# Delta rule of a three-block network: raised gates and gate projection moved to the group norm's products, the next keys' shift made early, fillers moved from inside the inverse to its two ends

## Chip, cores, metric

The kernel runs on one core of one Trainium2 chip. The metric is the device time of one execution in microseconds; lower is better. All arithmetic is in fp32; a projection is three matmuls per weight tile (high parts, low part of the input, low part of the weight), all of them with fp32r operands.

## What is computed

The network is three transformer-like blocks on 512 tokens of width 1024. The change touches one part of the second block, the RWKV-7 mixer: 8 heads of width 64, handled as four pairs of heads (128 channels). Cut to what matters:

```
r, k, v = token_shift(x @ w_r, x @ w_k, x @ w_v)          # x_prev mixed in with weight mu
log_decay = -0.6065 * sigmoid(w0 + tanh(w_lo) @ w_up)
a = sigmoid(a0 + a_lo @ a_up);  g = sigmoid(g_lo) @ g_up  # the "raised" gates
kk = normalize(k * k_k);  k = k * (1 + (a - 1) * k_a)
for t in tokens:                                          # the delta rule, per head
    sa = S @ (-kk_t)
    S  = S * w_t + sa (kk_t * a_t)^T + v_t k_t^T
    y_t = S @ r_t
y = group_norm(y) * gn_g + gn_b + sum(r * k * r_k) * v
out = y * g
```

Beside it the stage computes a gate projection of the block, `x @ gate_d`, two tiles of 128 columns for each pair, which only a later stage uses.

## The kernel before

`rwkv` runs four rounds, one for each pair p of heads. The recurrence is done in 8 chunks of 64 tokens: within a chunk the triangular system is inverted by five doubling steps, and a loop over the chunks carries the state. Each engine has its own program, in order; events (`ev.done`, `ev.wait`) and counters join them. Nothing is planned at run time: the order written per engine is the order.

**TensorE in a round:** `lora_up` (three fp32 matmuls, two passes each, raise the gates into banks 0, 4, 6); the projection `beside[p, 0]` (24 matmuls); 15 matmuls of piece 0 of the next pair's r (`ahead`); then a wait for "squared" and `head_ones @ tmp` ("normed", L1154); the other 9; `beside[p, 1]` (24); then the wait for "hats" and `mt_made` (L1165), the start of the inverse. In the inverse the steps i = 0 to 4 have fillers from piece 1 (keys, i = 1 and 2) and piece 2 (values, i = 4), 12 matmuls each (L365, as all projections). Then "ta_made" (L1245), g, h and r products (L1252 to L1267), the state loop (L1278, with three filler matmuls in each of n = 2 to 5), "mixed" (L1298). Last comes the group norm: "meaned" (L1303) needs both gathers, "varied" (L1305) needs "csquared".

**ScalarE:** waits for "stored" of the round before, makes the gates (L1325 to L1327; the first two are sigmoids), loads the exponential's table set (L1328), makes kn and its square (L1330, L1331), the exponentials (L1333 to L1335), the root, copies of gate banks, roundings of weights (`ring.round`), copies of v and ta (L1346, L1347), the inverse's copies (L1351), and at the end the norm's square (L1375), its root (L1377 to L1379) and "affine" (L1381). `ahead.move` (L415) takes a piece out of bank 7, the one bank that all three pieces of a pair share.

**VectorE:** the token shifts (L1405, L1406), scan and difference of the decays (L1414 to L1416), "clamped" (L1419), the hats (L1423 to L1433), masks (L1438 to L1443), updates of the inverse (L1465, L1466), states (L1494), the norm's centring (L1503), "scaled" (L1507), the output (L1509 to L1512, whose last is "stored"). `ring.rest` (L333) makes the low part of a weight, which the products of that weight wait for; it also frees the slot into which SyncE's queue loads the weight after next.

```
making, fetch = {1: (1, 0), 2: (1, 1), 4: (2, 0)}, {0: 0, 2: 1}   # step -> (piece, half); step -> piece moved
```

Of the kernel before, what the change touches and what calls it, by code (L numbers as in the profile page):

```python
# [14 lines left out]
ACT = mybir.ActivationFunctionType  # L15
ALU = mybir.AluOpType
# [6 lines left out]
DT = D // P  # L23
# [3 lines left out]
NC = S // CHUNK  # L27
# [1044 lines left out]
def rwkv(c, st, banks, b, block, x, w_d, up_d, y, lora, keep, kept, spare, gate_d, part_out, pad, following):  # L1072
# [5 lines left out]
    rkv = st.sb("rkv", [P, 3, S])  # L1078
# [16 lines left out]
    beside = {}  # L1095
# [8 lines left out]

    making, fetch = {1: (1, 0), 2: (1, 1), 4: (2, 0)}, {0: 0, 2: 1}
    by_tile = "p (t f) -> p t f"
    heads = [slice(64 * h, 64 * h + 64) for h in range(2)]

    def bank(n):
        return b[n][:, :].rearrange(by_tile, t=TT)  # L1110
# [29 lines left out]
    def _(pe):  # L1140
        def body(p, first, last_round):
            if first:
                ring.products(pe, beside[p, 0], b[2][:, :], x, DT, range(DT))
                pe.wait_ge(landed, 16)
                pe.wait_ge(pre, 3)
            for n, out in enumerate((0, 4, 6)):
                last = pe.matmul(b[out][:, :], up[:, p, n, :], lora[:, 1 if n < 2 else 2, :], start=True, stop=True)
            ev.done(last, "lora_up")
            if not first:
                ring.products(pe, beside[p, 0], b[2][:, :], x, DT, range(DT))  # L1150
            if not last_round:
                ahead.tensor(pe, p + 1, 0, some=range(5))
            ev.wait(pe, "squared", p)
            ev.done(pe.matmul(b[5][:, :], c.tab("head_ones"), tmp[:, :], start=True, stop=True), "normed")  # L1154
            if not last_round:
                ahead.tensor(pe, p + 1, 0, some=range(5, DT))
            ring.products(pe, beside[p, 1], b[3][:, :], x, DT, range(DT))
# [44 lines left out]
            def turn(src, done):  # L1202
# [3 lines left out]
                ev.done(last, done)  # L1206

            for i in range(steps):
                for k in range(2):
# [29 lines left out]
            for k in range(2):  # L1239
                ev.wait(pe, f"updated{k}", p)  # L1240
                for h in range(2):
                    for swap in range(2):
                        for t in (2 * k, 2 * k + 1):
                            for out, r_, rows in ((0, ta, heads[swap]), (1, tnv, heads[1 - swap])):
                                last = pe.matmul(bank(out)[rows, t, heads[h]], inv[rows, h, t, :], r_[rows, t, heads[h]],  # L1245
                                                 start=True, stop=True)
            ev.done(last, "ta_made")
            ev.wait(pe, "ta_here", p)
            for n in range(1, NC - 1):
# [25 lines left out]
            for n in range(1, NC - 1):  # L1275
                ev.wait(pe, "state", p, n - 1)
                at = n % 2 * CHUNK
                ev.done(pe.matmul(b[6][:, at:at + CHUNK], gt[:, n - 1, :], before(n), start=True, stop=True), "grown")  # L1278
                if n <= TT:
                    t = n - 1  # L1280
                    for h in range(2):
                        for m in range(2):
                            rows = heads[m]
                            out = b[2 + m][heads[h], t * CHUNK:(t + 1) * CHUNK]
                            pe.matmul(out, tnv[rows, t, heads[h]], rb[rows, h, t, :], start=t == 0, stop=False, skip_group_check=True)
                            pe.matmul(out, v[rows, t, heads[h]], rk[rows, h, t, :], start=False, stop=False, skip_group_check=True)
                if 2 <= n and not last_round:
                    if n < NC - 2:
                        ahead.tensor(pe, p + 1, 2, some=range(DT // 2 + n - 2, DT // 2 + n - 1))
            ev.wait(pe, "rfolded", p)  # L1290
            for slot in range(1, NC + 1):
                for h in range(2):
# [3 lines left out]
                    if n == NC - 1 and h == 0:  # L1296
                        ev.wait(pe, "state", p)
                    last = pe.matmul(b[2 + n % 2][heads[h], n // 2 * CHUNK:(n // 2 + 1) * CHUNK], before(n)[heads[h], :],  # L1298
                                     rhat[heads[h], n * CHUNK:(n + 1) * CHUNK], start=False, stop=n == NC - 1, skip_group_check=True)
            ev.done(last, "mixed")  # L1300
            ev.wait(pe, "gathered0", p)
            ev.wait(pe, "gathered1", p)
            ev.done(pe.matmul(b[0][:, :], c.tab("head_ones"), kn[:, :], start=True, stop=True), "meaned")  # L1303
            ev.wait(pe, "csquared", p)
            ev.done(pe.matmul(b[1][:, :], c.tab("head_ones"), tmp[:, :], start=True, stop=True), "varied")  # L1305
        each_round(4, body)

    @block.scalar
    def _(act):
# [6 lines left out]
        def gate(p, m):  # L1316
            act.wait_ge(ring.used, beside[p, m] + 1)
            act.activation(part_out[:, bass.ds(2 * p + m, 1), :].rearrange("p o t -> p (o t)"), b[2 + m][:, :],
                           ACT.Copy).then_inc(gate_left, 1)

        def body(p, first, last_round):
            if not first:
                ev.wait(act, "stored", p - 1)
            ev.wait(act, "lora_up", p)
            q.free(act.activation(ld[:, :], b[0][:, :], ACT.Sigmoid, bias=c.col("w0", p)))  # L1325
            q.free(act.activation(aa[:, :], b[4][:, :], ACT.Sigmoid, bias=c.col("a0", p)))
            ev.done(act.activation(gg[:, :], b[6][:, :], ACT.Copy), "gates")  # L1327
            act.preload_act_table_set("natural_log_exp_and_others")  # L1328
            ev.wait(act, "kshifted", p)
            q(act.activation(kn[:, :], rkv[:, 1, :], ACT.Copy, scale=c.col("k_k", p)))  # L1330
            ev.done(act.activation(tmp[:, :], kn[:, :], ACT.Square), "squared")  # L1331
            ev.wait(act, "decays", p)
# [13 lines left out]
            q.free(act.activation(v[:, :, :], bank(4), ACT.Copy))  # L1346
            ev.done(act.activation(ta[:, :, :], bank(5), ACT.Copy), "tcopied")  # L1347
            for i in range(steps):
                for k in range(2):
# [26 lines left out]
            ev.wait(act, "varied", p)  # L1376
            q(act.activation(g[:, :], b[1][:, :], ACT.Copy, scale=1.0 / 64, bias=64e-5))  # L1377
            q(act.activation(g[:, :], g[:, :], ACT.Ln))
# [6 lines left out]
    def _(dve):  # L1385
# [16 lines left out]
        def body(p, first, last_round):  # L1402
            def shift(n, mu, done=None):

                q(dve.tensor_tensor(rkv[:, n, :], pad[:, n, 0:S], pad[:, n, 1:S + 1], ALU.subtract))  # L1405
                last = dve.scalar_tensor_tensor(rkv[:, n, :], rkv[:, n, :], c.col(mu, p), pad[:, n, 1:S + 1], ALU.mult, ALU.add)  # L1406
                if done:
                    ev.done(last, done)
                else:
                    q.free(last)  # L1410
            ahead.landed(dve, p)
            shift(1, "k_mu", "kshifted")
            ev.wait(dve, "gates", p)
# [4 lines left out]
            ev.wait(dve, "normed", p)  # L1418
            ev.done(dve.tensor_scalar(tmp[:, :], b[5][:, :], 1e-24, None, ALU.max), "clamped")  # L1419
            shift(2, "v_mu")  # L1420
# [13 lines left out]
            if first:  # L1434
                dve.wait_ge(stowed, 16)
            for k in range(2):
                ev.wait(dve, "mt_made", p, k)
# [17 lines left out]
            for i in range(steps):  # L1455
                if i < steps - 1:
                    for k in range(2):
                        ev.done(dve.tensor_tensor(of(k, level[(i + 1) % 2]), of(k, mt), wide(f"level{i + 2}"), ALU.mult), f"level{k}")
                if i == 0 or not last_round and i in (1, 2, 4):
                    ring.rest(dve, beside[p, 0] + (3, 4, 5, None, 6)[i])  # L1460
# [41 lines left out]
            ev.wait(dve, "meaned", p)  # L1502
            ev.done(dve.scalar_tensor_tensor(kn[:, :], b[0][:, :], -1.0 / 64, kn[:, :], ALU.mult, ALU.add), "centred")  # L1503
            if not last_round:
                ring.rest(dve, beside[p, 0] + 7)
            ev.wait(dve, "croot", p)
# [2398 lines left out]
```

## Time and profile before

| | us |
|---|---|
| median of 3 runs | 3850.16 (3848.69 to 3851.2) |
| the profiled execution's own time | 3850.42 |
| its span, first to last instruction | 3848.6 |
| TensorE busy | 3682.0 |
| the delta rule's rounds in it | about 1463 to 1742 |

A row of the timeline gives start and length in microseconds from the span's start; matmuls are pipelined, so that one may start before the one ahead of it has ended. "Idle before" is time in which the engine had no instruction at work, with the instruction that released it. PEclk is the granted clock as a share of full speed.

### The profile page before, as it was taken

The page shows a single profiled execution, that of the slowest core. Times are in us where ns is not written, and L with a number is a line of the kernel's source. Part 1 is how long each engine was busy: PE and PEld are TensorE (multiplying, and loading weights), DVE is VectorE, ACT ScalarE, POOL GpSimd, SP SyncE. Part 2 cuts the span into 40 slices and gives each one's busy share as a digit, 9 for nine tenths or more (in the row PEclk, how much of TensorE's full clock was granted, in tenths as well). Part 3 has the DMA queues.
Part 4 walks back from the last instruction along what each step waited for, and adds up shares of the span by engine and source line. Part 5 has one row for each costly group of instructions (what it writes and reads, how often), then busy time and mean ns, then how long its engine had stood idle before and what let it go on. Part 6 is the DMA issues. An engine that isn't in the chain of part 4 may idle for free. (4 is left out here: it accounts for less than half of the span.)

```text
span 3848.6 us, 48163 instructions
## 1 busy us (share of the span) xinstructions
PE 3682.0 (96%) x19804; PEld 2997.7 (78%) x19804; DVE 1795.6 (47%) x2768; ACT 1326.5 (34%) x2153; POOL 1036.8 (27%) x540
## 2 busy tenths in 40 slices
PE   8999999999999988988999999999999999999998
PEld 7887777887788867777777777888788888787886
DVE  4334664333643345664434545772333462334663
ACT  3222563323322233433333333333343332444332
POOL 0000225553000000003445544554444444331000
PEclk9999999999999999999999999999999999999999
DMA  4333112222233322011212222223322222211222
GB/s 149 98 96 92 44 39 72 80 82 73 74 104 99 98 62 91 30 38 51 65 63 73 83 88 95 97 96 98 103 88 88 97 95 99 66 56 50 99 99 82
DMA packets 90090, 312.50 MB, mean 81 GB/s; under 512 B 10384, under 2 KB 11152, under 8 KB 89616
## 3 DMA queue, kind: packets, MB, share of 16 engines
q1 hardware_dynamic: 89872, 309.43, 25.1%
q8 instruction: 157, 2.57, 0.3%
q14 instruction: 61, 0.50, 0.0%
HBM read 305.16 MB, written 4.19 MB: 80 GB/s over the span
## 5 line engine op out<-in xcount | busy, mean ns | idle before, releaser
L333 POOL TENSOR_TENSOR w_lo<-w_raw,w_hi 128x1024 fp32r<-128x1024 f32 (+1 forms) x353 | 853.8, 2419 | 568.2 <-ACT w_hi L327 546.9
L365 PE MATMUL s_acc<-xn_hi,w_hi 128*128 128x512 f32 x1824 | 717.3, 393 | 36.7 <-DVE xn_lo L1837 16.1
L365 PE MATMUL s_acc<-xn_lo,w_hi 128*128 128x512 f32 x1824 | 712.9, 391 | 0.0
L365 PE MATMUL s_acc<-xn_hi,w_lo 128*128 128x512 f32 x1824 | 712.4, 391 | 0.0
L327 ACT ACTIVATE w_hi<-w_raw 128x1024 fp32r<-128x1024 f32 (+2 forms) x421 | 434.5, 1033 | 599.8 <-PE s_acc L365 500.5
L352 POOL CAST w_hi<-w_raw 128x1024 fp32r<-128x1024 f32 (+1 forms) x167 | 177.7, 1064 | 1475.2 <-DVE w_lo L333 781.9
L333 DVE TENSOR_TENSOR w_lo<-w_raw,w_hi 128x1024 fp32r<-128x1024 f32 (+1 forms) x235 | 283.3, 1206 | 366.3 <-ACT w_hi L327 365.5
L365 PEld LDWEIGHTS s_acc<-xn_hi,w_hi 128*128 128x128 f32 x1824 | 344.3, 189 | 113.6 <-DVE xn_lo L1837 17.7
L365 PEld LDWEIGHTS s_acc<-xn_lo,w_hi 128*128 128x128 f32 x1824 | 344.6, 189 | 72.1 <-issue 1.2
L365 PEld LDWEIGHTS s_acc<-xn_hi,w_lo 128*128 128x128 f32 x1824 | 344.3, 189 | 72.1
L365 PE MATMUL s_acc<-hidden_hi,w_hi 128*128 128x512 f32 x784 | 305.0, 389 | 0.0
L365 PE MATMUL s_acc<-hidden_lo,w_hi 128*128 128x512 f32 x784 | 305.0, 389 | 0.0
L365 PE MATMUL s_acc<-hidden_hi,w_lo 128*128 128x512 f32 x784 | 305.0, 389 | 0.0
L365 PE MATMUL rw_b<-xn_hi,w_hi 128*128 128x512 f32 x600 | 252.8, 421 | 2.8 <-DVE part L2458 1.8
L365 PE MATMUL rw_b<-xn_lo,w_hi 128*128 128x512 f32 x600 | 238.1, 397 | 0.0
L365 PE MATMUL rw_b<-xn_hi,w_lo 128*128 128x512 f32 x600 | 237.5, 396 | 0.0
L365 PEld LDWEIGHTS s_acc<-hidden_hi,w_hi 128*128 128x128 f32 x784 | 147.1, 188 | 30.6
L365 PEld LDWEIGHTS s_acc<-hidden_hi,w_lo 128*128 128x128 f32 x784 | 147.1, 188 | 30.5
L365 PEld LDWEIGHTS s_acc<-hidden_lo,w_hi 128*128 128x128 f32 x784 | 147.1, 188 | 30.5
L1872 DVE TENSOR_TENSOR x<-x,s_acc 128x512 f32<-128x512 f32 x48 | 33.0, 688 | 279.1 <-PE s_acc L365 279.1
L365 PE MATMUL hg_b<-xn_hi,w_hi 128*128 128x512 f32 x352 | 143.3, 407 | 12.8 <-ACT gates_h L2445 5.2
L365 PEld LDWEIGHTS rw_b<-xn_hi,w_hi 128*128 128x128 f32 x600 | 115.8, 193 | 32.7 <-issue 6.4
(642 smaller groups left out, 6151.4 us busy)
## 6 DMA issues: line engine op xcount, KB each, us to landing
w_raw<-in_f_up SPq DMA_DIRECT2D x132, 512.0 KB, 3.7
w_raw<-in_mg_w SPq DMA_DIRECT2D x64, 512.0 KB, 3.6
w_raw<-in_g_up SPq DMA_DIRECT2D x64, 512.0 KB, 3.5
w_raw<-in_f_down SPq DMA_DIRECT2D x48, 512.0 KB, 3.6
w_raw<-in_hg_w SPq DMA_DIRECT2D x32, 512.0 KB, 3.8
w_raw<-in_g_down SPq DMA_DIRECT2D x32, 512.0 KB, 3.5
w_raw<-in_fox_w SPq DMA_DIRECT2D x24, 512.0 KB, 3.6
w_raw<-in_f_down SPq DMA_DIRECT2D x24, 384.0 KB, 3.1
```

The lines of the kernel that those rows point to most:

```text
L327: act.activation(hi, raw, ACT.Copy).then_inc(self.rounded, 1)
L333: eng.tensor_tensor(lo, raw, value, ALU.subtract).then_inc(self.parted, 1)
L352: pool.tensor_copy(hi, raw).then_inc(self.rounded, 1)
L365: last = pe.matmul(out, w[:, slot, tile_cols(k)], v[:, k0 + k, :], start=start and k == 0 and n == 0, stop=stop and k == kt - 1 and n == 2)
L1872: made = dve.tensor_tensor(x[:, t, :], x[:, t, :], self.acc(t), ALU.add)
```

## The change

On TensorE the next pair's `lora_up` stands between "mixed" and "meaned"; half of the next `beside[p + 1, 0]` stands between "meaned" and "varied" and half behind "varied"; these three are then no longer at the start of the next round, and piece 0 is all behind "normed". ScalarE makes kn and its square ahead of the gates. VectorE shifts the next keys behind "centred". The first filler of the inverse stands ahead of its first step (piece 0 is moved out of bank 7 ahead of it, and the weight's low part is made right behind the hats), step 1 has none, and two of the four fillers of the state loop stand behind "ta_made". Banks are renumbered to suit.

```diff
-    making, fetch = {1: (1, 0), 2: (1, 1), 4: (2, 0)}, {0: 0, 2: 1}
+    making, fetch = {2: (1, 1), 4: (2, 0)}, {2: 1}
...
-            if not first:
-                ring.products(pe, beside[p, 0], b[2][:, :], x, DT, range(DT))
+        def body(p, first, last_round):
+            if first:
+                ring.products(pe, beside[p, 0], b[5][:, :], x, DT, range(DT))
+                pe.wait_ge(landed, 16)
+                pe.wait_ge(pre, 3)
+                lora_up(p)
+            ev.wait(pe, "squared", p)
+            ev.done(pe.matmul(b[1][:, :], c.tab("head_ones"), tmp[:, :], start=True, stop=True), "normed")
             if not last_round:
-                ahead.tensor(pe, p + 1, 0, some=range(5))
-            ev.wait(pe, "squared", p)
-            ev.done(pe.matmul(b[5][:, :], c.tab("head_ones"), tmp[:, :], start=True, stop=True), "normed")
-            if not last_round:
-                ahead.tensor(pe, p + 1, 0, some=range(5, DT))
+                ahead.tensor(pe, p + 1, 0)
...
+            if not last_round:
+                ahead.tensor(pe, p + 1, 1, some=range(DT // 2))
             for i in range(steps):
...
             ev.done(last, "ta_made")
+            if not last_round:
+                ahead.tensor(pe, p + 1, 2, some=range(DT // 2, DT // 2 + 2))
...
-                if 2 <= n and not last_round:
-                    if n < NC - 2:
-                        ahead.tensor(pe, p + 1, 2, some=range(DT // 2 + n - 2, DT // 2 + n - 1))
+                if n in (4, 5) and not last_round:
+                    ahead.tensor(pe, p + 1, 2, some=range(DT // 2 + n - 2, DT // 2 + n - 1))
...
             ev.done(last, "mixed")
+            if not last_round:
+                lora_up(p + 1)
             ev.wait(pe, "gathered0", p)
             ev.wait(pe, "gathered1", p)
-            ev.done(pe.matmul(b[0][:, :], c.tab("head_ones"), kn[:, :], start=True, stop=True), "meaned")
+            ev.done(pe.matmul(b[2][:, :], c.tab("head_ones"), kn[:, :], start=True, stop=True), "meaned")
+            if not last_round:
+                ring.products(pe, beside[p + 1, 0], b[5][:, :], x, DT, range(DT // 2))
             ev.wait(pe, "csquared", p)
-            ev.done(pe.matmul(b[1][:, :], c.tab("head_ones"), tmp[:, :], start=True, stop=True), "varied")
+            ev.done(pe.matmul(b[3][:, :], c.tab("head_ones"), tmp[:, :], start=True, stop=True), "varied")
+            if not last_round:
+                ring.products(pe, beside[p + 1, 0], b[5][:, :], x, DT, range(DT // 2, DT))
...
                 ev.wait(act, "stored", p - 1)
+            ev.wait(act, "kshifted", p)
+            q(act.activation(kn[:, :], rkv[:, 1, :], ACT.Copy, scale=c.col("k_k", p)))
+            ev.done(act.activation(tmp[:, :], kn[:, :], ACT.Square), "squared")
             ev.wait(act, "lora_up", p)
...
             act.preload_act_table_set("natural_log_exp_and_others")
-            ev.wait(act, "kshifted", p)
-            q(act.activation(kn[:, :], rkv[:, 1, :], ACT.Copy, scale=c.col("k_k", p)))
-            ev.done(act.activation(tmp[:, :], kn[:, :], ACT.Square), "squared")
...
             ev.done(act.activation(ta[:, :, :], bank(5), ACT.Copy), "tcopied")
+            if not last_round:
+                ahead.move(act, p + 1, 0)
...
-            shift(1, "k_mu", "kshifted")
+            if first:
+                shift(1, "k_mu", "kshifted")
...
+            ring.rest(dve, beside[p, 0] + 3)
             for k in range(2):
                 ev.wait(dve, "mt_made", p, k)
...
-                if i == 0 or not last_round and i in (1, 2, 4):
+                if not last_round and i in (1, 2, 4):
...
             if not last_round:
+                ahead.landed(dve, p + 1, 1)
+                shift(1, "k_mu", "kshifted", p + 1)
                 ring.rest(dve, beside[p, 0] + 7)
```

## Rows read from the trace of the kernel before

**Rows 1.** The page, part 1: busy time, share of the span, count.
```profile
PE 3682.0 (96%) x19804; PEld 2997.7 (78%) x19804; DVE 1795.6 (47%) x2768; ACT 1326.5 (34%) x2153; POOL 1036.8 (27%) x540
```

**Rows 2.** Windows view, one round: length, busy time by engine, clock.
```profile
1559.20:1631.00 71.80, 65.85 (x1070) 52.52 (x1070) 43.97 (x85) 26.57 (x45) 0.00 (x0) 0.98 0.12 38
```

**Rows 3.** Waits view of PE, delta rule's stage: total, times, longest.
```profile
PE rw_b L1174 <- DVE rw_inv L1443: 7.0, 8, 1.6
```

**Rows 4.** Timeline of PE, first boundary: start, length, instructions, [wait <- releaser].
```profile
1531.97 0.92 PE L1298 MATMUL rw_b<-rw_rhat,rw_state 64*64 64x64 f32 x24
1533.70 1.10 PE L1303 MATMUL rw_b<-rw_kn,table 128*128 128x512 f32 x2 [0.82 <-ACT rw_kn L1372]
1536.24 2.07 PE L1305 MATMUL rw_b<-rw_tmp,table 128*128 128x512 f32 x2 [1.45 <-ACT rw_tmp L1375]
...
1559.24 0.34 PE L1165 MATMUL rw_b<-rw_ahat,rw_bhat 64*64 64x64 f32 x8 [0.42 <-DVE rw_tmp L1433]
```

**Rows 5.** Timeline of ACT, first boundary.
```profile
1538.35 0.60 ACT L1377 ACTIVATE rw_g<-rw_b 128x512 f32<-128x512 f32 x1 [2.16 <-PE rw_b L1305]
...
1541.87 1.28 ACT L1325 ACT_TABLE_LOAD   x1
1544.53 0.69 ACT L1325 ACTIVATE rw_ld<-rw_b,column 128x512 f32<-128x512 f32 x1 [1.38 <-DVE y_lo L1512]
...
1546.31 1.28 ACT L1328 ACT_TABLE_LOAD   x1
...
1548.36 0.63 ACT L1331 ACTIVATE rw_tmp<-rw_kn 128x512 f32<-128x512 f32 x1
```

**Rows 6.** Timeline of DVE, first boundary.
```profile
1540.31 0.69 DVE L1507 TENSOR_TENSOR rw_kn<-rw_kn,rw_g 128x512 f32<-128x512 f32 x1 [3.65 <-ACT rw_g L1379]
...
1543.80 0.69 DVE L1512 TENSOR_TENSOR y_lo<-rw_kn,y_hi 128x512 fp32r<-128x512 f32 x1
...
1546.32 0.43 DVE L1414 TENSOR_SCALAR rw_ld<-rw_ld 128x512 f32<-128x512 f32 x1 [0.44 <-ACT rw_gg L1327]
...
1549.37 0.75 DVE L1406 SCALAR_TENSOR_TENSOR rw_rkv<-rw_rkv,column,rw_pad 128x512 f32<-128x512 f32 x1
1551.34 0.69 DVE L1419 TENSOR_SCALAR rw_tmp<-rw_b 128x512 f32<-128x512 f32 x1 [1.21 <-PE rw_b L1154]
...
1558.44 0.74 DVE L1433 SCALAR_TENSOR_TENSOR rw_tmp<-rw_rkv,column 128x512 f32<-128x512 f32 x1
```

**Rows 7.** Timelines of DVE and PE, last boundary.
```profile
1687.59 0.69 DVE L1512 TENSOR_TENSOR y_lo<-rw_kn,y_hi 128x512 fp32r<-128x512 f32 x1
...
1702.55 0.34 PE L1165 MATMUL rw_b<-rw_ahat,rw_bhat 64*64 64x64 f32 x8 [1.47 <-DVE rw_tmp L1433]
```

**Rows 8.** Timelines of PE and DVE, first round.
```profile
1469.25 2.81 PE L1147 MATMUL rw_b<-low,rw_up 128*128 128x512 f32 x6 [0.44 <-ACT low L1313]
...
1471.95 0.75 DVE L1406 SCALAR_TENSOR_TENSOR rw_rkv<-rw_rkv,column,rw_pad 128x512 f32<-128x512 f32 x1
...
1477.77 0.69 DVE L1419 TENSOR_SCALAR rw_tmp<-rw_b 128x512 f32<-128x512 f32 x1
```

**Rows 9.** Timelines of ACT and PE, second round's inverse.
```profile
1562.86 0.59 ACT L1347 ACTIVATE rw_ta<-rw_b 128x512 f32<-128x512 f32 x1
...
1569.59 0.50 PE L365 MATMUL rw_b<-xn_hi,w_hi 128*128 128x512 f32 x1
...
1572.54 0.68 PE L1174 MATMUL rw_b<-rw_part,rw_inv 64*64 64x64 f32 x16
```

**Rows 10.** Timeline of PE, first round's state loop.
```profile
1522.83 0.58 PE L1252 MATMUL rw_b<-rw_bt,rw_ta 64*64 64x64 f32 x24 [0.70 <-ACT rw_ta L1367]
...
1525.22 0.41 PE L1278 MATMUL rw_b<-rw_ht,rw_gt 128*128 128x64 f32 x2 [0.37 <-DVE rw_ht L1484]
...
1526.07 0.43 PE L1278 MATMUL rw_b<-rw_state,rw_gt 128*128 128x64 f32 x2
...
1527.65 0.33 PE L1278 MATMUL rw_b<-rw_state,rw_gt 128*128 128x64 f32 x2
```

More of the change, by code:

```diff
@@ L1140, in _, with lora_up @@
     def _(pe):
-        def body(p, first, last_round):
-            if first:
-                ring.products(pe, beside[p, 0], b[2][:, :], x, DT, range(DT))
-                pe.wait_ge(landed, 16)
-                pe.wait_ge(pre, 3)
+        def lora_up(p):
             for n, out in enumerate((0, 4, 6)):
@@ L1148, in body @@
             ev.done(last, "lora_up")
-            if not first:
-                ring.products(pe, beside[p, 0], b[2][:, :], x, DT, range(DT))
-            if not last_round:
-                ahead.tensor(pe, p + 1, 0, some=range(5))
-            ev.wait(pe, "squared", p)
-            ev.done(pe.matmul(b[5][:, :], c.tab("head_ones"), tmp[:, :], start=True, stop=True), "normed")
-            if not last_round:
-                ahead.tensor(pe, p + 1, 0, some=range(5, DT))
+        def body(p, first, last_round):
[6 more added lines that the diff above has]
+            ev.done(pe.matmul(b[1][:, :], c.tab("head_ones"), tmp[:, :], start=True, stop=True), "normed")
+            if not last_round:
+                ahead.tensor(pe, p + 1, 0)
             ring.products(pe, beside[p, 1], b[3][:, :], x, DT, range(DT))
@@ L1317, in gate @@
             act.wait_ge(ring.used, beside[p, m] + 1)
-            act.activation(part_out[:, bass.ds(2 * p + m, 1), :].rearrange("p o t -> p (o t)"), b[2 + m][:, :],
+            act.activation(part_out[:, bass.ds(2 * p + m, 1), :].rearrange("p o t -> p (o t)"), b[5 - 2 * m][:, :],
                            ACT.Copy).then_inc(gate_left, 1)
@@ L1376, in body @@
             ev.wait(act, "varied", p)
-            q(act.activation(g[:, :], b[1][:, :], ACT.Copy, scale=1.0 / 64, bias=64e-5))
+            q(act.activation(g[:, :], b[3][:, :], ACT.Copy, scale=1.0 / 64, bias=64e-5))
             q(act.activation(g[:, :], g[:, :], ACT.Ln))
@@ L1402, in body, with shift @@
         def body(p, first, last_round):
-            def shift(n, mu, done=None):
+            def shift(n, mu, done=None, p=p):
                 q(dve.tensor_tensor(rkv[:, n, :], pad[:, n, 0:S], pad[:, n, 1:S + 1], ALU.subtract))
@@ L1418, in body @@
             ev.wait(dve, "normed", p)
-            ev.done(dve.tensor_scalar(tmp[:, :], b[5][:, :], 1e-24, None, ALU.max), "clamped")
+            ev.done(dve.tensor_scalar(tmp[:, :], b[1][:, :], 1e-24, None, ALU.max), "clamped")
             shift(2, "v_mu")
@@ L1502, in body @@
             ev.wait(dve, "meaned", p)
-            ev.done(dve.scalar_tensor_tensor(kn[:, :], b[0][:, :], -1.0 / 64, kn[:, :], ALU.mult, ALU.add), "centred")
+            ev.done(dve.scalar_tensor_tensor(kn[:, :], b[2][:, :], -1.0 / 64, kn[:, :], ALU.mult, ALU.add), "centred")
             if not last_round:
+                ahead.landed(dve, p + 1, 1)
+                shift(1, "k_mu", "kshifted", p + 1)
                 ring.rest(dve, beside[p, 0] + 7)
```

## The prediction

> **What bounds the kernel now.** I read the page first: TensorE (PE) is busy 96% of the span, VectorE (DVE) 47%, ScalarE (ACT) 34% [rows 1]. A kernel like that gains only where PE idles, so I cut out the delta rule's stage and took one of its rounds by the windows view: 71.8 us long, PE busy 65.85, granted clock 0.98 of full [rows 2]. The waits view of the four rounds has as its largest entry the wait of the inverse's first blocks for DVE, 7.0 us in 8 waits [rows 3]. What remains are the waits at a round's end, which the PE timeline shows: "meaned" is waited for 0.82 us, "varied" 1.45, and then varied's two passes take 2.07 us where meaned's, of the same shape, take 1.10: the granted clock there is the lower of the two levels, 1.2 GHz instead of 2.4, after a stretch in which PE mostly waited [rows 4].
>
> The reader is to see one more thing in the same rows. The round's first products, "mt_made" (L1165), start at 1559.24 after a wait of 0.42 us for DVE's L1433, the last elementwise operation of the front; in the last round that wait is 1.47 us [rows 4, 7]. PE's queue has just run out when L1433 ends. So from the end of "mixed" (1532.89) to mt_made (1559.24) there are two chains of nearly one length: PE's 72 products and small matmuls, and the elementwise chain norm, "stored", gates, decays, shifts, hats. Both must become shorter for a gain. The ACT and DVE timelines tell how the second is made up [rows 5, 6].
>
> **Part 1: raised gates and gate projection around the norm's products.** PE's work is only reordered. In the old order the raised gates (six passes) and 39 products lay between varied and "normed", under the chain croot, scaled, affine, stored, gates, squared. In the new order lora_up stands before meaned, 12 products between meaned and varied, 12 after varied, and normed waits for "squared" with nothing else ahead of it.
>
> - lora_up takes 2.81 us at full clock [rows 8], about 2.7 until the next matmul may start. It fits into a gap of 0.82. Meaned starts at about 1532.7 + 2.7 = 1535.4 instead of 1533.70.
> - Meaned holds PE for 0.9, twelve products for 2.95 (1569.59 to 1572.54 in [rows 9]), so varied starts at 1539.2 instead of 1536.24, though "csquared" (1536.2 before, now 1.7 later) would have let it start at 1537.9.
> - PE has not waited, so I take varied at 1.10 and not 2.07. It ends at 1540.3 instead of 1538.31: **+1.9 us** on the chain at each of three boundaries. Bounds: +1.0 (lora_up wholly under the gather) to +2.9 (varied stays at half clock).
>
> Everything from L1377 to "stored" then moves by that much. DVE's early shift of the next keys and its w_lo fit before L1507: they are 1.4 and 1.2 us, and DVE stands idle there for 3.65 us now with its w_lo done [rows 6]; without that hole they would cost 1.4.
>
> **Part 2: ACT's order.** Before, the load of the sigmoid's table runs at 1541.87, while ACT waits for stored; the sigmoid starts at 1544.53, right when L1512 ends (1543.80 + 0.69), and the gates end at 1546.3, 1.8 us after stored [rows 5, 6]. Now the two operations for "squared" (L1330 and L1331) come first after stored, 1.40 us together (from the load's end at 1547.59 to 1548.36 + 0.63). They need no table change, as they run among exponentials now. The table load stands directly ahead of the instruction that needs it, hence behind the square. It costs 1.28 [rows 5]. Gates end at stored + 1.4 + 1.3 + 1.8 = 4.5, which is 2.7 later.
>
> DVE is in order and has given away the key shift, which covered 1.4 us of that wait. From gates on: L1414 to the end of the shift of r is 3.72 (1546.32 to about 1550.04). Clamped would start at stored + 8.25; now it starts at 6.85 (1551.34 - 1544.49), because normed comes late. From clamped to the end of L1433 all is back to back, 7.84 [rows 6]. Mt_made comes at stored + 16.15 instead of 14.75: **+1.4**. At the last boundary it is 1702.55 - 1688.28 = 14.27 now [rows 7]: **+1.9**. The unknown is the load's place: from 0 (still hidden) to 1.3; I take 1.3, since its start in [rows 5] is the end of the instruction before it in program order. With 0, PE decides: normed at stored + 1.5, then 1.8 to 2.1 at half clock, then 48 products (4 x 2.95 = 11.8) give 15.3, hence +0.5, +0.5 and +1.0.
>
> The Trainium skill (ScalarE: Activation LUTs, What ACT_TABLE_LOAD costs) gives 1.28 us for the load and 1.38 us more of drain, 2.66 for every switch. The trace agrees with the load and shows no drain between it and L1330. By the page the three boundaries would cost 4.1 us more, 3864.
>
> PE's wait for squared is the new stall: the second twelve products end at 1539.2 + 0.9 + 2.95 = 1543.05, squared comes at 1544.5 + 1.9 + 1.4 = 1547.8, so 4.7 us. Queued behind it are normed and 48 products, and the clock will be low at first. By the 15.3 above they end about 0.9 us ahead of hats, so I charge nothing for them.
>
> **First round.** Here gates are also behind the square: the key shift ends at 1472.7, squared comes at 1474.1, gates at 1475.8, and clamped 3.7 later at 1479.5 instead of 1477.77 [rows 8]: **+1.8**. No table load, the sigmoid's table is in place.
>
> **Part 3: fillers of the inverse.** The first half of piece 1 now precedes the inverse's first blocks. It writes b7, which holds piece 0 until ACT moves it, and ACT moves it after the copies of v and ta. L1347 starts at 1562.86, and one copy (0.5) later the move takes 0.6: PE may start at 1563.97 [rows 9]. PE's last matmul ahead of it is issued at 1562.3, so it waits about 1.65 there, where the blocks' two waits come to 1.75 a round now (7.0 over four) [rows 3]: the filler covers next to nothing of that stall. 2.95 of filler later the blocks run without waiting, and step 1 loses its filler. Net gain 0.3 per round. DVE's w_lo before the masks costs 0.4 ahead of the blocks; in rounds 0 to 2 the filler hides it, in the last round there is none: **+0.4**.
>
> Six products after "ta_made" cover the wait of 0.70 and cost 0.7 beyond it. Two steps of the state loop lose their filler: 1526.07 to 1527.65 is 1.58 with one, and without one the state's own latency holds it at 0.85 (1525.22 to 1526.07) [rows 10]; the two save 1.36. Net 0.65 per round. Together parts of three rounds: 3 x 0.95 = **-2.8**. Bounds: 0 to -5 (the whole of the inverse's waits gone).
>
> SP's queue: load order and slots are unchanged, and only the first w_lo of a round comes earlier. No transfer is late.
>
> **Sum.** 3 x 1.9 + 1.4 + 1.4 + 1.9 + 1.8 + 0.4 - 2.8 = +9.8 us. The profiled execution took 3850.42 (span 3848.6), 0.26 over the median of the runs: 3860.
>
> **The rivals.**
>
> *The load stays hidden.* If the table's load still runs under stored, the boundaries cost 0.5, 0.5 and 1.0 in part 2: +7.4, 3857.6; with part 1 at its lower bound too, 3854. For it: it is hidden now. Against: two operations will stand ahead of it.
>
> *PE is cold in the inverse.* PE idles about 1 us ahead of mt_made and then 1.65 ahead of the filler. If that lowers the clock as at a boundary, blocks and fillers run at half speed for a while: 0.97 us for a pair of passes like varied's [rows 4], and up to twice that if it lasts as long again: 1 to 2 per round, 3863 to 3866. The same kind of waits (0.42, then 1.75 in two) is there already, and the round of [rows 2] kept 0.98 of the clock, the boundary included.
>
> *The drain.* If ACT stands still after each load for as long as the load itself, three switches behind the square cost 1.28 more each: 3864. In [rows 5] the instruction after a load follows at once. (The page's rule above is of this kind.)
>
> *Faster: PE is the bound.* If the elementwise chain had slack, filling 0.82 + 1.45 and saving 0.97 of half clock at three boundaries gives 9.7, and with part 3 the time is 3838. It decides only if the way from mixed to mt_made falls from 26.35 us to PE's own work, about 22 (72 products at 0.23, lora_up 2.7, three pairs of passes at 0.9), where I get 29.6. Both waits for L1433 [rows 4, 7] speak against it.
>
> **How the numbers follow.** A measurement here can tell 0.2%, 7.7 us. The sum as worked out, 3858 to 3863: 0.50 (0.03 of it under 0.2%). Load hidden: 0.22, 0.17 of it within 0.2%. Cold inverse: 0.12. Drain: 0.04. PE bound, in whole or part: 0.12, of which 0.02 within 0.2%. Slower 0.47 + 0.05 + 0.12 + 0.04 = 0.68; same 0.22; faster 0.10. The range takes in all but the faster rival and the edges: 3853 to 3865.
>
> **What would show it.** In the new profile: L1303's counterpart without a wait and about 1.7 us later after mixed; varied at 1.1 us; normed with a wait of 4 to 5 us for the square and about 2 us long; a table load between square and sigmoid; DVE without idle from gates to hats; mt_made's wait for L1433's counterpart near 1 us; the new filler waiting 1.6 us for pad's copy. Wrong I would be if the table load came before stored, or if mt_made followed the products without a wait.

## The result, and the profile after

The changed kernel takes **3865.18 us** (median of 5 runs, 3861.87 to 3868.31) against 3851.20 for the kernel before on the same chip (5 runs, 3848.69 to 3854.69): a ratio of 1.0036, 95% interval 1.0021 to 1.0051. It is slower, as forecast, but by 14.0 us where the sum gave 9.8, and 0.18 us outside the range. On which side of the range's edge it falls is luck: the five runs spread over 6.4 us. What has to be accounted for is 14.0 instead of 9.8. The profiled execution took 3868.31, span 3866.4.

The page says only that the same TensorE work (19804 instructions) fills a longer span; 7.5 us more of it is busy time, beside a mean granted clock of 0.979 where it was 0.982 [rows 1]:

```profile
PE 3689.5 (95%) x19804; PEld 3003.9 (78%) x19804; DVE 1794.9 (46%) x2768; ACT 1325.2 (34%) x2153; POOL 1036.4 (27%) x540
```

The PE waits of the stage, largest first (releaser, total us, times, longest), answer [rows 3]. The 7.0 us of the inverse's first blocks have shrunk to 1.8, as the new filler covers them in three rounds. In their place stand the wait of "normed" for the square, 4 times up to 4.9, and one of 6.7 for the hats:

```profile
PE rw_b L1154 <- ACT rw_tmp L1335: 16.8, 4, 4.9
...
PE rw_b L1165 <- DVE rw_tmp L1445: 6.7, 1, 6.7
...
PE rw_b L365 <- ACT rw_pad L415: 5.0, 3, 1.7
...
PE rw_b L1174 <- DVE rw_inv L1456: 1.8, 2, 1.6
```

The first boundary on PE, beside [rows 4]: end of mixed, lora_up, meaned, varied, normed, the last product ahead of the inverse, mt_made, the new filler.

```profile
1532.58 0.91 PE L1301 MATMUL rw_b<-rw_rhat,rw_state 64*64 64x64 f32 x24
1533.43 2.84 PE L1144 MATMUL rw_b<-low,rw_up 128*128 128x512 f32 x6
1536.11 1.02 PE L1308 MATMUL rw_b<-rw_kn,table 128*128 128x512 f32 x2
...
1539.70 1.02 PE L1312 MATMUL rw_b<-rw_tmp,table 128*128 128x512 f32 x2
...
1548.37 2.07 PE L1154 MATMUL rw_b<-rw_tmp,table 128*128 128x512 f32 x2 [4.88 <-ACT rw_tmp L1335]
1549.45 1.42 PE L365 MATMUL rw_b<-xn_hi,w_hi 128*128 128x512 f32 x1
...
1562.61 0.39 PE L365 MATMUL rw_b<-xn_hi,w_lo 128*128 128x512 f32 x1
1563.11 0.34 PE L1165 MATMUL rw_b<-rw_ahat,rw_bhat 64*64 64x64 f32 x8
...
1567.98 0.50 PE L365 MATMUL rw_b<-xn_hi,w_hi 128*128 128x512 f32 x1 [1.67 <-ACT rw_pad L415]
```

Both waits of the norm are gone, yet varied starts 6.21 us after the end of mixed (1539.70 - 1533.49), where it was 3.35 before. Varied is back at full clock (1.02 against 2.07) and so ends only 1.81 us later than before (7.23 against 5.42). The half clock has moved behind the wait for the square: normed takes 2.07, the product behind it 1.42, and the next ones 0.63 each until 1553.65, where they take 0.39 from then on. ACT at the same boundary, beside [rows 5]:

```profile
1546.93 0.72 ACT L1334 ACTIVATE rw_kn<-rw_rkv,column 128x512 f32<-128x512 f32 x1 [2.68 <-DVE y_lo L1527]
1547.68 0.63 ACT L1335 ACTIVATE rw_tmp<-rw_kn 128x512 f32<-128x512 f32 x1
1548.33 1.28 ACT L1337 ACT_TABLE_LOAD   x1
1549.62 0.69 ACT L1337 ACTIVATE rw_ld<-rw_b,column 128x512 f32<-128x512 f32 x1
...
1551.40 1.28 ACT L1340 ACT_TABLE_LOAD   x1
```

ACT waited 2.68 us for stored with no table load under it. The load comes behind the square, and DVE, beside [rows 6], stands idle for 4.59 us until the gates, where it was 0.44:

```profile
1546.20 0.69 DVE L1527 TENSOR_TENSOR y_lo<-rw_kn,y_hi 128x512 fp32r<-128x512 f32 x1
...
1551.48 0.43 DVE L1426 TENSOR_SCALAR rw_ld<-rw_ld 128x512 f32<-128x512 f32 x1 [4.59 <-ACT rw_gg L1339]
...
1562.31 0.74 DVE L1445 SCALAR_TENSOR_TENSOR rw_tmp<-rw_rkv,column 128x512 f32<-128x512 f32 x1
```

From stored (1546.89) to the end of the hats (1563.05) it is 16.16 us. PE's last product ends at 1563.00: both chains end together, and nearly so in the first round (hats 1488.08, products 1488.58) and at the second boundary (1637.47, 1637.76).

The stage is cut at two marks, the start of mixed's last matmul and that of mt_made (read from the PE timelines of each kernel, in us; each row is one profiled execution). "Stage" is from the first gate product to the last mixed. It grew by 13.1 us, beside the 14.0 of the medians. The two profiled executions lie 17.8 apart in span: the other 4.7 are code before and behind the stage that was not changed. What follows the stage varied from 2109 to 2118 us between the profiled executions of all kernels, which is why the runs below are compared by stage as well as by median.

| kernel | stage | first front | mixed to mt_made, 3 boundaries | mt_made to mixed, 4 rounds |
|---|---|---|---|---|
| before | 273.7 | 22.56 | 26.58, 26.47, 26.10 | 46.98, 45.37, 45.37, 34.24 |
| after | 286.8 | 24.66 | 29.83, 30.01, 29.82 | 44.77, 44.57, 44.73, 38.41 |
| last round's low part late | 283.1 | 24.63 | 29.83, 29.96, 29.84 | 44.84, 44.53, 44.75, 34.76 |
| table load early | 285.6 | 24.62 | 30.01, 28.53, 28.43 | 44.75, 44.88, 44.70, 39.72 |
| norm's products clear | 282.2 | 24.61 | 27.09, 27.09, 27.09 | 44.71, 46.07, 45.81, 39.72 |
| fillers alone | 267.9 | 22.54 | 24.97, 24.97, 25.01 | 44.47, 44.41, 45.96, 35.58 |
| wait for square covered | 291.3 | 24.28 | 29.82, 29.82, 29.82 | 46.15, 46.09, 47.05, 38.22 |
| raised decay first | 281.0 | 24.59 | 30.01, 28.53, 25.14 | 44.74, 44.76, 44.73, 38.53 |
| combined | 262.1 | 21.32 | 23.27, 23.28, 23.26 | 45.96, 44.59, 44.60, 35.78 |

The three boundaries, the first three rounds' inverses and the first front came out within 1.3 us each of what the sum said. The last round did not: 38.41 instead of 34.24, where 0.4 had been charged. Differences of 1 to 1.5 us in one round say little by themselves: with the fillers alone the last round, whose instructions are those of the kernel before, takes 35.58 instead of 34.24, at a granted clock of 0.95 instead of 1.00.

### The profile page after: what moved, and what is told of

It reads as the page before. It is cut to its first block and busy times, and to the rows that moved or that the text cites. A ratio compares the mean times of both kernels' runs of the same rounds, so it can differ in the third digit from the quotient of the medians.

```text
span 3866.4 us, 48166 instructions
## 1 busy us (share of the span) xinstructions
PE 3689.5 (95%) x19804; PEld 3003.9 (78%) x19804; DVE 1794.9 (46%) x2768; ACT 1325.2 (34%) x2153; POOL 1036.4 (27%) x540
## 3 DMA queue, kind: packets, MB, share of 16 engines
q8 instruction: 157, 2.57, 0.3%
## 5 line engine op out<-in xcount | busy, mean ns | idle before, releaser
L333 POOL TENSOR_TENSOR w_lo<-w_raw,w_hi 128x1024 fp32r<-128x1024 f32 (+1 forms) x353 | 853.0, 2417 | 569.6 <-ACT w_hi L327 548.9
L352 POOL CAST w_hi<-w_raw 128x1024 fp32r<-128x1024 f32 (+1 forms) x167 | 178.1, 1066 | 1492.5 <-DVE w_lo L333 784.2
L333 DVE TENSOR_TENSOR w_lo<-w_raw,w_hi 128x1024 fp32r<-128x1024 f32 (+1 forms) x235 | 283.3, 1206 | 366.5 <-ACT w_hi L327 365.7
```

Of the source, the lines that this page charges most:

```text
L333: eng.tensor_tensor(lo, raw, value, ALU.subtract).then_inc(self.parted, 1)
L352: pool.tensor_copy(hi, raw).then_inc(self.rounded, 1)
```

## The experiments

The kernel before had a median of 3850.09 beside the first four and 3851.32 beside the last three.

**The last round's low part late.** The changed kernel, with DVE's `w_lo` of the last round back in step 0 of its inverse.

```diff
-            ring.rest(dve, beside[p, 0] + 3)
+            if not last_round:
+                ring.rest(dve, beside[p, 0] + 3)
...
-                if not last_round and i in (1, 2, 4):
+                if last_round and i == 0 or not last_round and i in (1, 2, 4):
```

> The changed kernel, with the last round's first weight low part made inside the inverse's step 0 again, as before the change (rounds 0 to 2 keep the early one). Collision theory: the early low part in the last round lets GpSimd start its own low part just when VectorE makes the masks that the inverse waits for; one mask took 2.56 us instead of 0.42. Without it the last round is 2.1 us shorter, and 0.4 more because the low part no longer stands ahead of the masks: 2.5 us off the changed kernel, about 11.5 us over the kernel before. Rival, that the half clock of TensorE is all of the last round's excess of 4.2 us: no difference, about 14 us over the kernel before.

Measured: 3860.28 us (ratio 1.0028, 1.0017 to 1.0038), 4.9 below the changed kernel's median; the last round 34.76, so 3.65 less where 2.5 was expected. The rival, no difference, falls. Why is seen in the changed kernel on POOL and DVE. The next stage's program on POOL begins with a wait for the last low part of this stage (`pool.wait_ge(c.ring.parted, c.ring.first_part)`, L3238). So POOL's cast and low part of a weight of the next stage (L352, L333) are released by DVE's `w_lo` of the last round, and moving that `w_lo` moved them too, into the masks that the inverse waits for:

```profile
1712.09 1.22 DVE L333 TENSOR_TENSOR w_lo<-w_raw,w_hi 128x1024 fp32r<-128x1024 f32 x1
...
1714.22 0.47 DVE L1453 TENSOR_TENSOR rw_inv<-rw_mt,table 128x256 f32<-128x256 f32 x1
1714.62 2.56 DVE L1454 TENSOR_TENSOR rw_level_a<-rw_mt,table 128x256 f32<-128x256 f32 x1
1717.10 0.41 DVE L1455 TENSOR_TENSOR rw_tri<-table,rw_tri 128x256 f32<-128x256 f32 x1
```

POOL at the same time:

```profile
1713.38 1.04 POOL L352 CAST w_hi<-w_raw 128x1024 fp32r<-128x1024 f32 x1 [784.17 <-DVE w_lo L333]
1714.50 2.40 POOL L333 TENSOR_TENSOR w_lo<-w_raw,w_hi 128x1024 fp32r<-128x1024 f32 x1
```

One mask takes 2.56 us, the mask behind it 0.41 again, and the long one ends just after POOL's operation does. In the experiment POOL comes later, and the same mask takes 0.42:

```profile
1715.01 0.42 DVE L1455 TENSOR_TENSOR rw_level_a<-rw_mt,table 128x256 f32<-128x256 f32 x1
...
1719.66 1.21 DVE L333 TENSOR_TENSOR w_lo<-w_raw,w_hi 128x1024 fp32r<-128x1024 f32 x1
```

Its POOL:

```profile
1722.06 2.36 POOL L333 TENSOR_TENSOR w_lo<-w_raw,w_hi 128x1024 fp32r<-128x1024 f32 x1
```

The Trainium skill (GPSIMD Engine Reference, Specifications) says that GpSimd shares its SBUF interfaces with VectorE and that a VectorE instruction with two SBUF inputs can contend for them; both operations here have two, and the trace agrees, with 2.56 against 0.42. In the experiment POOL's operation still meets a pair of DVE's on two tiles, later in the inverse, as it does in the kernel before (1712.66, 1.81 for two instead of 0.76); an operation beside it that reads a bank and one tile keeps its 0.41:

```profile
1722.39 0.41 DVE L1480 TENSOR_TENSOR rw_inv<-rw_inv,rw_b 128x256 f32<-128x256 f32 x1
...
1723.33 1.72 DVE L1472 TENSOR_TENSOR rw_level_a<-rw_mt,table 128x256 f32<-128x256 f32 x2
```

All nine traces bear it out. In the five kernels that make the last round's `w_lo` ahead of the masks, that mask takes 2.56 or 2.57 us and the last round 38.2 to 39.7; in the four others the mask takes 0.42 and the last round 34.2 to 35.8. PE's side of it, in the changed kernel: mt_made, the transposes behind the delayed blocks, and a group of the inverse that serves as a mark:

```profile
1712.23 0.49 PE L1165 MATMUL rw_b<-rw_ahat,rw_bhat 64*64 64x64 f32 x8 [6.67 <-DVE rw_tmp L1445]
...
1720.99 1.07 PE L1205 MATMUL rw_b<-table,rw_bhat 128*128 128x128 f32 x4
...
1724.56 0.57 PE L1174 MATMUL rw_b<-rw_inv,rw_part 64*64 64x64 f32 x14
```

In the experiment:

```profile
1712.68 0.49 PE L1165 MATMUL rw_b<-rw_ahat,rw_bhat 64*64 64x64 f32 x8 [6.65 <-DVE rw_tmp L1445]
...
1719.33 0.65 PE L1205 MATMUL rw_b<-table,rw_bhat 128*128 128x128 f32 x4
...
1721.37 0.57 PE L1174 MATMUL rw_b<-rw_inv,rw_part 64*64 64x64 f32 x13
```

**The table load early.** `preload` of the sigmoid's table ahead of the wait for stored.

```diff
             if not first:
+                act.preload_act_table_set("sigmoid_and_others")
                 ev.wait(act, "stored", p - 1)
```

> The changed kernel, with the sigmoid's table loaded right behind affine, under the wait for stored, instead of between the square and the sigmoid. Elementwise-chain theory: gates come 1.3 us earlier at each boundary; at the first two TensorE's 48 products end only 0.1 us ahead of the hats now, so almost nothing is gained there, at the last, where 24 products end 6.7 us early, 1.3: 1.5 us off the changed kernel, about 12.5 over the kernel before. Rival, that the table load is the greater part of the loss: 1.3 at each of three boundaries or more, 4 us off, about 10 over the kernel before.

Measured: 3861.31 (ratio 1.0031, 1.0018 to 1.0044). The load lies under the wait again, and the boundaries change by +0.2, -1.5 and -1.4. The median is 3.9 below the changed kernel's, the rival's number, and the stage is 1.2 shorter (the boundaries 2.7 less, the last round 1.3 more at a lower clock), near the theory's 1.5: the totals don't tell the two apart, the boundaries do. The load's price is seen clean at the third, where PE has nothing of a next pair to do: 1.39. At the first, the hats end at 1557.81 and mt_made starts at 1559.45, behind the last product: PE is what ends last, and nothing is gained, as the theory said and the rival did not. At the second, where the theory expected nothing either, both end together (1632.70, 1632.93), and PE's share of the gain comes from the clock, 0.93 in the stretch 1608 to 1632 where the changed kernel had 0.86 (the stretch lies inside that boundary in both). ACT at the first boundary:

```profile
1540.46 1.28 ACT L1332 ACT_TABLE_LOAD   x1
...
1543.12 0.72 ACT L1335 ACTIVATE rw_kn<-rw_rkv,column 128x512 f32<-128x512 f32 x1 [1.37 <-DVE y_lo L1528]
```

**The norm's products clear.** lora_up and all 24 gate products stand behind varied.

```diff
-            if not last_round:
-                lora_up(p + 1)
             ev.wait(pe, "gathered0", p)
...
-            if not last_round:
-                ring.products(pe, beside[p + 1, 0], b[5][:, :], x, DT, range(DT // 2))
...
-                ring.products(pe, beside[p + 1, 0], b[5][:, :], x, DT, range(DT // 2, DT))
+                lora_up(p + 1)
+                ring.products(pe, beside[p + 1, 0], b[5][:, :], x, DT, range(DT))
```

> The changed kernel, with the raised gates and all 24 products of the gate projection behind varied, so that nothing of the next round stands between mixed and varied. Elementwise-chain theory: meaned and varied start when their operands are there, croot comes 1.9 us earlier at each of three boundaries, although TensorE now waits for the gather and the square and varied runs at half clock again: 5.7 us off the changed kernel, about 8.3 over the kernel before. Rival, that TensorE's idle time sets the rounds: 2.3 us of waits and 1 of half clock come back at each boundary and 4.7 of the wait for squared go, so 1.4 off at two boundaries and nothing at the last, about 11 over.

Measured: 3856.30 (ratio 1.0020, 1.0011 to 1.0030), 8.9 below the changed kernel's median and 4.6 by stage. Each boundary is 2.7 to 2.9 shorter, the last too, where the rival gave nothing, and more than the 1.9 charged. PE waits 0.82 and 1.45 again, exactly as in [rows 4], and this time varied is at full clock after them:

```profile
1530.27 1.10 PE L1306 MATMUL rw_b<-rw_kn,table 128*128 128x512 f32 x2 [0.82 <-ACT rw_kn L1380]
...
1532.81 1.12 PE L1308 MATMUL rw_b<-rw_tmp,table 128*128 128x512 f32 x2 [1.45 <-ACT rw_tmp L1383]
```

So 1.9 was the price against a kernel whose varied ran at half clock; against a clean norm the work put ahead of varied costs 2.76 (it ends 7.23 against 4.47 after mixed). Part is given back: two inverses are 1.1 to 1.5 us longer, and the last round 1.3.

**Fillers alone.** The kernel before with part 3 only: fillers at the inverse's ends, two of the state loop's moved behind "ta_made", the piece moved earlier, the last round's `w_lo` where it was.

```diff
-    making, fetch = {1: (1, 0), 2: (1, 1), 4: (2, 0)}, {0: 0, 2: 1}
+    making, fetch = {2: (1, 1), 4: (2, 0)}, {2: 1}
...
+            if not last_round:
+                ahead.tensor(pe, p + 1, 1, some=range(DT // 2))
             for i in range(steps):
```

> The kernel before with only the fillers moved from inside the inverse to its ends (piece 0 moved out ahead of step 0, the weight's low part early in rounds 0 to 2 but not in the last); the round's front as before. My sum's third part: 0.95 us off in each of three rounds, 2.8 us faster than the kernel before. Rival, that the wait for bank 7 and the state's latency eat it: no difference. If the inverse's waits went wholly: 5 us faster.

Measured: 3843.56 (ratio 0.9985, 0.9976 to 0.9994): this part alone is a gain, of 6.5 us where 2.8 was expected, but most of it is not the fillers' own. By stage it is 5.8. The four rounds change by -2.51, -0.96, +0.59 and +1.34. Only the second is at full clock in both kernels, and there the gain is 0.96, against 0.95 charged; in the first the kernel before has a stretch at half clock (mean granted clock of the round 0.96), in the third this one (0.96). The boundaries shorten by 1.1 to 1.6 each, 4.2 in all, though no instruction of them was changed: the granted clock no longer falls at varied, which takes 1.13 after the same wait.

```profile
1532.61 1.13 PE L1308 MATMUL rw_b<-rw_tmp,table 128*128 128x512 f32 x2 [1.45 <-ACT rw_tmp L1380]
```

**The wait for the square covered.** 15 products of piece 0 ahead of normed, as in the kernel before.

```diff
+            if not last_round:
+                ahead.tensor(pe, p + 1, 0, some=range(5))
             ev.wait(pe, "squared", p)
...
-                ahead.tensor(pe, p + 1, 0)
+                ahead.tensor(pe, p + 1, 0, some=range(5, DT))
```

> The changed kernel, with 15 products of piece 0 ahead of normed again, so that TensorE's new wait of 4.7 us for the square is filled with 3.4 us of work. Elementwise-chain theory: TensorE is done with its products earlier and waits for the hats instead; mixed to mt_made stays at 29.6 to 29.8 us (29.83, 30.01, 29.82 in the changed kernel), and the time stays within 1 us of the changed kernel's. Rival, that TensorE's idle time sets the rounds: 3.4 us less at two boundaries and in the first round 1.5, 8 us off the changed kernel.

Measured: 3869.82 (ratio 1.0054, 1.0041 to 1.0067), 4.6 above the changed kernel's median and 4.5 by stage, where a difference within 1 was expected. Mixed to mt_made stays at 29.82, as expected: PE's largest new wait was no cause of the loss, and the rival, 8 us off, falls. The time goes to the next wait instead, for the hats, 21.2 us in four. What was not expected is that the three inverses after it are 1.4 to 2.3 us longer, at a granted clock of 0.93 to 0.96 where the changed kernel has 1.00:

```profile
PE rw_b L1167 <- DVE rw_tmp L1447: 21.2, 4, 6.1
PE rw_b L1156 <- ACT rw_tmp L1337: 7.9, 3, 4.9
```

**The raised decay first.** ACT makes the first sigmoid (with its load) ahead of the wait for stored; DVE waits for it alone until "decays", and for the gates after that.

```diff
+            ev.wait(act, "lora_up", p)
+            ev.done(act.activation(ld[:, :], b[0][:, :], ACT.Sigmoid, bias=c.col("w0", p)), "raised")
             if not first:
                 ev.wait(act, "stored", p - 1)
...
-            ev.wait(act, "lora_up", p)
-            q.free(act.activation(ld[:, :], b[0][:, :], ACT.Sigmoid, bias=c.col("w0", p)))
...
-            ev.wait(dve, "gates", p)
+            ev.wait(dve, "raised", p)
             q(dve.tensor_scalar(ld[:, :], ld[:, :], -DECAY_SCALE, None, ALU.mult))
...
             ev.wait(dve, "decays", p)
+            ev.wait(dve, "gates", p)
```

> The changed kernel, with the decay's sigmoid (whose tile is free by then) and its table load ahead of the wait for stored, and VectorE's decays waiting for that sigmoid alone; the other two gates come behind the square and are waited for where they are read. Elementwise-chain theory: the hats come 4.5 us earlier after stored; at the first two boundaries TensorE, with its wait for the square, half clock and 48 products, is then the later one and holds mt_made where it is, at the last boundary all 4.5 are gained: 4.5 us off the changed kernel in all. Rival, that the late gates cost little: under 2 us. If nothing held TensorE: 13 us.

Measured: 3860.42 (ratio 1.0024, 1.0015 to 1.0033), 4.8 below the changed kernel's median where 4.5 was expected; boundaries +0.2, -1.5, -4.7. At the last, where PE has no products of a next pair to do, the whole saving of the elementwise chain arrives; at the first two PE's products end last (at the second, hats at 1631.36 and mt_made at 1634.82), so PE's own limit there is 30.0 or 28.5, the same two numbers as with the table load early, at a granted clock of 0.86 (1535 to 1560) and 0.93 (1608 to 1632).

**Combined.** The late `w_lo`, the decay first, lora_up between meaned and varied, all gate products behind varied, and 9 products of piece 0 ahead of normed. The lines of the late `w_lo` and of the decay are those shown above.

```diff
+            if not last_round:
+                ahead.tensor(pe, p + 1, 0, some=range(3))
             ev.wait(pe, "squared", p)
...
-            if not last_round:
-                lora_up(p + 1)
...
             ev.done(pe.matmul(b[2][:, :], c.tab("head_ones"), kn[:, :], start=True, stop=True), "meaned")
             if not last_round:
-                ring.products(pe, beside[p + 1, 0], b[5][:, :], x, DT, range(DT // 2))
+                lora_up(p + 1)
             ev.wait(pe, "csquared", p)
...
-                ring.products(pe, beside[p + 1, 0], b[5][:, :], x, DT, range(DT // 2, DT))
+                ring.products(pe, beside[p + 1, 0], b[5][:, :], x, DT, range(DT))
```

> Both chains shortened: the early decay sigmoid of the run before; the raised gates between meaned and varied; the gate projection behind varied and 9 products of piece 0 ahead of normed; the fillers at the inverse's ends; the last round's low part in step 0. Elementwise-chain theory: varied ends about where it did in the kernel before (4.65 us after mixed and at full clock, instead of 3.6 and half), stored 6.2 later, the hats 11.65 after that: mixed to mt_made 23.6 us instead of 26.5, TensorE's work ends at the same moment; the first round's front 1.1 shorter, the inverse and the state loop 0.8 to 0.95 a round: 11 us faster than the kernel before, about 0.3%. Rival, that the clock's half-speed stretches decide and fall where they will: 6 us, as with the fillers alone.

Measured: **3835.33** (5 runs, 3834.14 to 3839.40; ratio 0.9963, 0.9950 to 0.9977), faster than both kernels. It is 16.0 below the median of the kernel before where 11 was expected; the stage is 11.6 shorter, and the other 3.5 us between the profiled executions lie in code that was not changed. A boundary takes 23.27 us (23.6 expected), where PE's own work had been put at about 22. At the first, PE's view:

```profile
1528.54 0.92 PE L1303 MATMUL rw_b<-rw_rhat,rw_state 64*64 64x64 f32 x24
1530.28 1.10 PE L1308 MATMUL rw_b<-rw_kn,table 128*128 128x512 f32 x2 [0.82 <-ACT rw_kn L1383]
1531.21 2.74 PE L1144 MATMUL rw_b<-low,rw_up 128*128 128x512 f32 x6
1533.79 1.02 PE L1312 MATMUL rw_b<-rw_tmp,table 128*128 128x512 f32 x2
...
1542.46 1.13 PE L1156 MATMUL rw_b<-rw_tmp,table 128*128 128x512 f32 x2
```

Meaned starts 0.82 after mixed again, varied needs no wait, and normed is at full clock. The hats end at 1552.45, the last product at 1552.44.

## Why the prediction was off

**Two chains, and PE's shorter work alone gains nothing: right.** Covering PE's wait left the boundaries at 29.82, with PE then waiting up to 6.1 us for the hats. The faster rival falls: 29.8 and not 22. PE was closer behind than worked out, though: its products were to end 0.9 us ahead of the hats with mt_made waiting for them, and in the first round and at the first two boundaries both end within 0.5 us. So one of the prediction's two signs of being wrong is there, mt_made following the products without a wait. It doesn't make PE the bound, as the 29.82 shows, but the 0.9 us of slack was not there: the half clock behind the wait for the square had been counted for normed alone, and it lasted into the products. Hence the early load and the early decay gained nothing at the first boundary, and all at the third.

**Part 1, +1.9: right for this pair of kernels** (1.81). Meaned had no wait and came 1.81 later after mixed (1.7 forecast), varied took 1.02. By its own rows the working gives 1.99 (1540.3 - 1538.31), not 1.9. It set varied's return to full clock, 0.97, against its price, and in this pair of kernels that is so (1.05). It did not see that the half clock could go without the change: with the norm's products clear, varied takes 1.12 after the same waits, and against that kernel the price is 2.76.

**Part 2, +1.4, +1.4, +1.9: right.** Load behind the square, square awaited for 4.88 (4.7 forecast), 16.16 from stored to the hats' end (16.15 forecast), boundaries 3.25, 3.54 and 3.72 longer (3.3, 3.3 and 3.8). The drain rival falls: the load starts at 1548.33 and takes 1.28, and the sigmoid starts at 1549.62. So does the Trainium skill's 2.66 for a switch (ScalarE: Activation LUTs, What ACT_TABLE_LOAD costs): here it cost 1.29. The hidden load is excluded too; its +1.0 at the last boundary was worked out with 48 products, where PE has 24, and the early load shows about 0.5 there (28.43 less 26.10 and part 1's 1.81). By its own terms that rival's +7.4 is +7.1.

**First round, +1.8** (1.73 by its own rows): measured 2.1. The hats end 24.23 us after the front's start, 1.7 later than before, and PE's products, at half clock behind the wait for the square, end 0.5 after them.

**Part 3, -2.8.** The filler waited 1.67 (1.65 forecast). Against the kernel before the three rounds gave 2.21, 0.80 and 0.64 instead of 0.95 each. The first holds about 1.6 that is not the fillers' doing: the first inverse before is that much longer than the next two (46.98 against 45.37), at a granted clock of 0.96 where they have 1.00. That is luck, and it took 1.3 us off the miss of the total. The 0.3 per round that the inverse was to gain is not worked out there from any row; the 0.95 that it is part of came out as 0.96 in the one round that the fillers alone show at full clock on both sides.

**The step that failed: "DVE's w_lo before the masks costs 0.4 ... in the last round there is none: +0.4", and with it "only the first w_lo of a round comes earlier. No transfer is late".** It measured +4.17. The `w_lo` itself cost nothing: the masks start 1.20 us after mt_made with it (1713.43) as without it (1713.88 after 1712.68). That is so because mt_made ran at half clock; in the kernel before they start 0.76 after it, so by that number the 0.4 charged would have been paid at full clock. What counted was what it releases. Against mt_made, the group of the inverse that I take as a mark (1724.56 after, 1721.37 with the late `w_lo`, 1710.70 before) comes 12.33, 8.69 and 8.15 us on. POOL's collision with one mask is 2.11 of that (the transposes L1205 stand 8.76 and 6.65 on), a second half-clock stretch behind the delayed blocks 1.53, and the rest, 0.54, mt_made itself at half clock after its wait of 6.67. The cold inverse had been a rival for every round, at 1 to 2 us; it came in the last only, and by the late `w_lo`, which is without the second stretch, the early one brought most of it. The reasoning listed SP's queue and left out POOL's. The range ended at 3865 although that rival, with its chance of 0.12, reached 3866.

By stage the sum of 9.8 became 13.1. Against the terms, the last round is +3.8, the first front +0.3, and the first three rounds, each with the boundary behind it, -1.3, +0.4 and +0.2.

Open is why the clock falls at some waits and not at others like them (varied after 1.45 us in [rows 4], not in the fillers alone).

## What to carry to other kernels

Moving an instruction moves all that it releases: list the engines that wait on it, GpSimd's queue among them, and see which operands their work meets there. A wait of the busiest engine is worth filling only if the chain that releases what follows becomes shorter too; fill it and shorten the chain together, as the combined kernel does. A table load written ahead of a wait ran under it here (1540.46, with the load early); written behind it, it cost 1.29 us, and taking it away gave its own price back (1.39) only at the boundary where nothing else ended last.

## Not expected of the hardware

A VectorE operation on two SBUF tiles took 2.56 us instead of 0.42 while a GpSimd operation of 2.40 us ran, in all five kernels where the two met at that place. TensorE's half-clock stretches moved to places where no instruction had changed: with only the fillers moved, varied went from 2.07 to 1.13, and covering one wait lengthened the inverses by 1.4 to 2.3. Each such stretch is worth about as much as a term of the sum here.
